# Sixteen expert half rows placed between the products that build the second weight matrix of a PEER layer

**Profile.** The page is one execution under the profiler, slowest core; times in us unless marked ns, Lnnn a source line. Parts: engine busy times, 40 slices in busy tenths (PEclk is TensorE's granted clock), DMA queues, the critical chain, the costliest instruction groups (busy, mean ns, idle before and its releaser), DMA issues.

```text
span 1880.7 us, 13797 instructions
## 1 busy us (share of the span) xinstructions
PE 1498.9 (80%) x4521; PEld 750.8 (40%) x4521; DVE 1323.4 (70%) x1813; ACT 431.3 (23%) x1158; POOL 896.4 (48%) x666
## 2 busy tenths in 40 slices
PE   5989999999999565555546566555699999899995
PEld 3434464565459321211111133332574444344442
DVE  3127888675138988888888898889775665555667
ACT  3011221120122312121212268665350000000000
POOL 0002243311005788788778878867305555443331
PEclk8999999999999767676686687777559999899998
DMA  9998998796658999999999999989409999999997
GB/s 359 363 348 312 341 352 300 299 339 215 227 192 337 371 418 419 418 419 419 419 418 419 419 383 391 387 359 409 179 1 359 413 413 413 415 414 414 415 414 282
DMA packets 164022, 666.96 MB, mean 355 GB/s; under 512 B 16432, under 2 KB 19056, under 8 KB 124784
## 3 DMA queue, kind: packets, MB, share of 16 engines
q0 software_dynamic: 92160, 486.58, 64.6%
q1 hardware_dynamic: 71792, 179.51, 25.2%
HBM read 661.74 MB, written 4.29 MB: 354 GB/s over the span
## 4 chain that ended last, share of the span: by engine, by line
PE 52%; POOL 16%; DMA 11%; DVE 11%; issue 6%; ACT 3%; SPq 1%; DVEq 0%; ACTq 0%; POOLq 0%
PE PS L1863 22%; POOL arena L560 16%; DMA arena<-in_expert_u,arena 7%; PE PS L1754 6%; PE PS L1613 6%; PE PS L1514 5%; DVE arena L1319 4%; PE PS L1495 3%; PE PS L1857 2%; PE PS L1830 2%; DMA arena<-in_expert_v 2%; DMA arena<-in_expert_v,arena 1%; PE PS L1470 1%; DMA arena<-in_w_in 1%; PE PS L1637 1%
## 5 line engine op out<-in xcount | busy, mean ns | idle before, releaser
L1319 DVE CUSTOM_DVE_ANT_0 arena<-arena 128x2048 f32<-128x2048 f32 x256 | 579.5, 2289 | 115.8 <-DMA arena<-in_expert_u,arena 114.3
L560 POOL DMA_INDIRECT arena<-in_expert_v,arena x256 | 384.0, 1500 | 389.0 <-DVE arena L1361 136.1
L1830 PE MATMUL PS<-arena 128*128 128x512 f32 x512 | 362.9, 853 | 213.8 <-DMA arena<-in_expert_v,arena 173.6
L560 POOL DMA_INDIRECT arena<-in_expert_u,arena x256 | 415.0, 1621 | 183.5 <-DVE arena L1294 89.4
L1863 PE MATMUL PS<-arena 128*128 128x512 f32 x1024 | 445.1, 597 | 12.3 <-DMA arena<-in_expert_v 11.6
L1863 PEld LDWEIGHTS PS<-arena 128*128 128x128 f32 x1024 | 195.6, 192 | 261.3 <-issue 244.4
L1830 PEld LDWEIGHTS PS<-arena 128*128 128x128 f32 x512 | 123.6, 265 | 425.6 <-DMA arena<-in_expert_v,arena 272.5
L1361 DVE SCALAR_TENSOR_TENSOR arena<-arena 128x1024 f32<-128x1024 f32 x95 | 122.0, 1285 | 109.6 <-DMA arena<-in_expert_v,arena 107.8
L1857 PE MATMUL PS<-arena 128*128 128x128 f32 (+1 forms) x512 | 107.2, 385 | 97.4 <-ACT arena L884 55.7
L1036 DVE SCALAR_TENSOR_TENSOR arena<-arena 128x1024 f32<-128x1024 f32 x120 | 161.0, 1342 | 24.7 <-DMA arena<-in_w_mod 21.8
L490 POOL DMA_DIRECT2D arena<-in_w_mod x128 | 68.6, 537 | 221.4 <-DVE arena L1036 193.1
(11 more groups left out here) (236 smaller groups left out, 1310.6 us busy)
## 6 DMA issues: line engine op xcount, KB each, us to landing
arena<-in_w_mod POOLq DMA_DIRECT2D x128, 512.0 KB, 6.9
arena<-in_expert_v SPq DMA_DIRECT2D x128, 512.0 KB, 7.9
arena<-in_w_mod SPq DMA_DIRECT2D x32, 1024.0 KB, 14.3
arena<-in_w_in SPq DMA_DIRECT2D x28, 1024.0 KB, 14.9
arena<-in_w_out SPq DMA_DIRECT2D x16, 1024.0 KB, 13.0
arena<-in_w_query SPq DMA_DIRECT2D x8, 1024.0 KB, 8.4
arena<-in_x SPq DMA_DIRECT2D x4, 1024.0 KB, 6.5
arena<-cum_rows SPq DMA_DIRECT2D x4, 1024.0 KB, 10.5
```

The source lines that it names most:

```text
L560: nc.gpsimd.indirect_dma_start(slot, None, table, bass.IndirectOffsetOnAxis(ap=rows[:, n:n + 1], axis=0),).then_inc(arrived, 16)
L1319: V.tensor_tensor_reduce(out=rows, in0=rows, in1=h2row[u // PH], scale=1.0, scalar=0.0, op0=ALU.mult, op1=ALU.add, accum_out=dots[:, u % B ...
L1830: ins = M(PS[:, b, :], diag_slot[m % DIAGS], vslot[m % V_SLOTS][:, b * NQ:(b + 1) * NQ], start=(m == 0), stop=(m == BLK - 1))
```

**Timings so far.**

- measured, median: 1879.47 us
- profiled execution, own time: 1882.49 us
- its span: 1880.7 us
- TensorE busy: 1498.9 us (80%)
- VectorE busy: 1323.4 us (70%)
- GpSimd busy: 896.4 us (48%)
- ScalarE busy: 431.3 us (23%)
- chain that ended last: PE 52%, POOL 16%, DMA 11%, DVE 11%

**Computes.**

```python
def block(tb):                                    # 128 tokens
    q = (tb @ w_query).reshape(tbn, PEER_HEADS, PEER_KEY_DIM)
    s1, s2 = ...                                  # scores against 128 + 128 keys
    v1, i1 = lax.top_k(s1, PEER_TOPK)
    v2, i2 = lax.top_k(s2, PEER_TOPK)
    cand = (v1[..., :, None] + v2[..., None, :]).reshape(...)
    top_s, pos = lax.top_k(cand, PEER_TOPK)
    idx = jnp.take_along_axis(cand_idx, pos, axis=-1)
    gate = jax.nn.softmax(top_s, axis=-1)
    u = expert_u[idx]
    v = expert_v[idx]
    act = jax.nn.gelu(jnp.einsum('td,thkd->thk', tb, u), approximate=False)
    return jnp.einsum('thk,thkd->td', gate * act, v)
x = x + gf_x * rms_norm(y_f, g_post_ffn[layer])   # y_f: both blocks' outputs
```

**Change tried.** Block 0's last 16 half rows leave the dots' phase; each second batch of block 1's scatter is followed by one of them, and the first two items are loaded among their gathers. The last unit's routing moves from behind the scatter stage to behind dots 217 and 221. In the dots' phase block 0's scatter products come three dots later than before (and ScalarE's copy of them one more). The gain rows and the residual rows are loaded from ScalarE's queue in place of SyncE's, and block 0 is closed after all items in place of after item 107, with squares and products of the closing reordered. Two of the ring's slots are swapped.

```diff
--- before.py
+++ after.py
@@ -56,15 +56,16 @@
 TILES = 4
 LAST_TILES = 4
 DIAGS = 5
-V_AT = {n: [m for m in range(BLK) if 20 + 203 * m // BLK == n] for n in range(N_DENSE)}
-H_AT, G_AT = [{n + 2 * b: b for b in range(BATCHES)} for n in (146, 150)]
-T_AT, T_MORE = 140, 216
+V_EARLY = 112
+V_AT = {n: [m for m in range(V_EARLY) if 20 + 203 * m // V_EARLY == n] for n in range(N_DENSE)}
+H_AT, OH_AT, G_AT, OUT_AT = [{n + 2 * b: b for b in range(BATCHES)} for n in (146, 150, 153, 154)]
+T_AT, T_MORE = 140, 218
 ITEMS = [x for i in range(2 * TOPK) for x in (("u", N_DENSE + i), ("pair", BLK + 2 * i))]
 ITEMS += [x for i in range(TOPK) for x in (("full", N_DENSE + 2 * i), ("full", N_DENSE + 2 * i + 1), ("pair", BLK + 4 * TOPK + 2 * i))]
 ACT_BATCHES = [b for b in range(BATCHES, 2 * BATCHES) if b % 4 == 3]
 N_RING = 4
 ROWS = [m for kind, i in ITEMS for m in {"u": [], "pair": [i, i + 1], "full": [i]}[kind]]
-GAIN_AT, CLOSE_AT = 100, 107
+GAIN_AT = 100
 TAILS, MORE_TAILS = 4, 8
 MASKED = -1e30
 LOWEST = -3.0e38
@@ -178,7 +179,7 @@
         uslot = [at(8 * s, D) for s in range(NU)]
         early = [at(k, D) for k in (112, 120, 128, 191, 104)]
         vslot = [at(64 + 4 * s, HALF) for s in range(V_SLOTS)]
-        bring = [at(k, D) for k in (152, 64, 72, 199)]
+        bring = [at(k, D) for k in (152, 199, 64, 72)]
         tile = [at(k, HALF) for k in (191, 195, 172, 178)]
         acc = at(160, D)
         G = [at(k, P * P).rearrange("p (i t) -> p i t", i=P) for k in (80, 0)]
@@ -463,11 +464,6 @@
 
             for i in range(NKEYS):
                 tile_load(i)
-                if i == NKEYS // 2:
-                    grow_load(3)
-                    sp.wait_ge(dram_out, 80)
-                    for t in range(2):
-                        sp.dma_start(x1row[t], x1_dram[t * P:(t + 1) * P, :]).then_inc(grow_in, 16)
             for i in range(2 * PARTS):
                 t, q = divmod(i, PARTS)
                 part = slice(q * D // PARTS, (q + 1) * D // PARTS)
@@ -592,10 +588,11 @@
                 slot, arrived = bring[k % N_RING], early_in[k % N_RING]
                 if k == 0:
                     pool.wait_ge(sc_ps, UNITS)
-                elif k in (1, 2):
+                elif k == 1:
+                    pool.wait_ge(idx_ready, UNITS)
+                    pool.wait_ge(slots_ps, 3)
+                elif k in (2, 3):
                     pool.wait_ge(v_used, BLK)
-                elif k == 3:
-                    pool.wait_ge(idx_ready, UNITS)
                 if k >= N_RING:
                     before, j = ITEMS[k - N_RING]
                     if before == "u":
@@ -615,7 +612,13 @@
                 gather_u(n)
                 for m in V_AT[n]:
                     gather_v(m)
-            for k in range(len(ITEMS)):
+            for m in range(V_EARLY, V_EARLY + V_SLOTS):
+                gather_v(m)
+            item_load(0)
+            item_load(1)
+            for m in range(V_EARLY + V_SLOTS, BLK):
+                gather_v(m)
+            for k in range(2, len(ITEMS)):
                 item_load(k)
 
 
@@ -906,7 +909,7 @@
                         n = u * TOPK + j
                         A(coef[:, n:n + 1], gelu[:, p, j:j + 1], ACT.Copy, scale=gate[:, p, j:j + 1]).then_inc(coef_done, 1)
                     act.wait_ge(coef_done, u * TOPK + GR * (g + 1))
-                    if g == 0 and 1 <= u < UNITS - 1:
+                    if g == 1 and 1 <= u < UNITS - 1:
                         softmax_exp(u + 1)
                     first = u * TOPK + GR * g
                     for n in range(first, first + GR):
@@ -918,19 +921,23 @@
                             coef_out(0)
                         if n == T_MORE:
                             slots_out(1)
-                        if n in G_AT:
-                            g_out(G_AT[n])
+                        if n in OUT_AT:
+                            g_out(OUT_AT[n])
                         if n in H_AT:
                             second_halves(H_AT[n])
 
             for u in range(DENSE):
                 unit(u)
             coef_out(1)
+            for m in range(V_EARLY, V_EARLY + V_SLOTS):
+                diagonal(m)
             second_halves(ACT_BATCHES[0])
             for b in range(BATCHES, 2 * BATCHES):
                 g_out(b)
-                if b + 3 in ACT_BATCHES[1:]:
-                    second_halves(b + 3)
+                if b + 4 in ACT_BATCHES[1:]:
+                    second_halves(b + 4)
+                if b % 2 and V_EARLY + V_SLOTS + (b - BATCHES) // 2 < BLK:
+                    diagonal(V_EARLY + V_SLOTS + (b - BATCHES) // 2)
             for u in range(DENSE, UNITS):
                 unit(u)
 
@@ -941,15 +948,19 @@
                 act.wait_ge(var_ready, ROOT_F + blk + 1)
                 A(fss[:, blk:blk + 1], fss[:, blk:blk + 1], ACT.Sqrt).then_inc(std_ready, 1)
 
+            act.wait_ge(tile_used, NKEYS // 2)
+            act.wait_ge(dram_out, 80)
+            nc.scalar.dma_start(Grow[3], rows_dram[KT * 3:KT * 4, :].rearrange("k p -> (k p)").unsqueeze(0).to_broadcast([P, D])).then_inc(grow_in, 16)
+            for t in range(2):
+                nc.scalar.dma_start(x1row[t], x1_dram[t * P:(t + 1) * P, :]).then_inc(grow_in, 16)
             act.wait_ge(v_used, BLK)
-            act.wait_ge(tile_used, NKEYS // 2)
             square(0, PS[:, 0:2, :].rearrange("p b n -> p (b n)"), 0)
             A(warm, ident[:, 0:1], ACT.Sqrt)
+            act.wait_ge(row_added, len(ROWS))
+            square(1, acc[:, 0:HALF], 4)
             act.wait_ge(blk_done, 1)
             square(2, PS[:, 2:4, :].rearrange("p b n -> p (b n)"), 1)
             last_root(0)
-            act.wait_ge(row_added, len(ROWS))
-            square(1, acc[:, 0:HALF], 4)
             for h in range(2):
                 act.wait_ge(right_added, h + 1)
                 part = slice(HALF + h * NQ, HALF + (h + 1) * NQ)
@@ -1320,8 +1331,8 @@
                                        scalar=0.0, op0=ALU.mult, op1=ALU.add,
                                        accum_out=dots[:, u % BUF, j:j + 1]).then_inc(u_used, 1)
 
-            keys_after = {FIRST_KEYS_AFTER: 1} | {TOPK * (r - 1) + KEYS_AFTER: r for r in range(2, UNITS)}
-            pairs_after = {FIRST_PAIRS_AFTER: 1} | {TOPK * (r - 1) + PAIRS_AFTER: r for r in range(2, UNITS)}
+            keys_after = {FIRST_KEYS_AFTER: 1, N_DENSE - 7: UNITS - 1} | {TOPK * (r - 1) + KEYS_AFTER: r for r in range(2, UNITS - 1)}
+            pairs_after = {FIRST_PAIRS_AFTER: 1, N_DENSE - 3: UNITS - 1} | {TOPK * (r - 1) + PAIRS_AFTER: r for r in range(2, UNITS - 1)}
             weights_after = {FIRST_WEIGHTS_AFTER: 0} | {TOPK * (r - 1) + WEIGHTS_AFTER: r for r in range(1, UNITS)}
 
             def one_hot(dst, a, b):
@@ -1385,7 +1396,7 @@
             def close(blk):
 
                 f = fss[:, blk:blk + 1]
-                dve.wait_ge(fsq_ready, {0: 2, 1: 5}[blk])
+                dve.wait_ge(fsq_ready, {0: 3, 1: 5}[blk])
                 n = {0: 2, 1: 3}[blk]
                 step(V.tensor_reduce(f, fsq[:, 4 * blk:4 * blk + n], AX.X, ALU.add))
                 ts(f, f, 1.0 / D, EPS, ALU.mult, ALU.add).then_inc(var_ready, 1)
@@ -1413,31 +1424,29 @@
                     pick_keys(keys_after[n])
                 if n in pairs_after:
                     pick_pairs(pairs_after[n])
-                if n in G_AT:
-                    first_halves(G_AT[n])
+                if n in OH_AT:
+                    first_halves(OH_AT[n])
             for b in range(BATCHES, 2 * BATCHES):
                 first_halves(b)
                 if b not in ACT_BATCHES:
                     second_halves(b)
-            pick_keys(UNITS - 1)
-            pick_pairs(UNITS - 1)
             for k in range(len(ITEMS)):
                 item(k)
                 if ITEMS[k] == ("u", N_DENSE + TOPK - 1):
                     weights(UNITS - 1)
-                if k == CLOSE_AT:
-                    close(0)
                 if k == GAIN_AT:
                     dve.wait_ge(fsq_ready, 1)
                     dve.wait_ge(grow_in, 96)
                     dve.wait_ge(tile_used, 100)
                     tt(grown[0][:, 0:HALF], PS[:, 0:2, :].rearrange("p b n -> p (b n)"), Grow[3][:, 0:HALF], ALU.mult)
+            dve.wait_ge(tile_used, 112)
+            tt(grown[1][:, 0:HALF], acc[:, 0:HALF], Grow[3][:, 0:HALF], ALU.mult)
+            close(0)
             for h in range(2):
                 part = slice(HALF + h * NQ, HALF + (h + 1) * NQ)
                 dve.wait_ge(blk_done, 2 + h)
                 tt(acc[:, part], acc[:, part], PS[:, 4 + h, :], ALU.add).then_inc(right_added, 1)
             dve.wait_ge(right_added, 2)
-            tt(grown[1][:, 0:HALF], acc[:, 0:HALF], Grow[3][:, 0:HALF], ALU.mult)
             close(1)
 
 
@@ -1878,6 +1887,8 @@
             coef_transpose(1)
             for b in range(BATCHES):
                 scatter(BATCHES + b)
+                if b % 2:
+                    expert_rows(V_EARLY + b // 2)
```

**Estimate beforehand.** The prediction took transfers to bound the dots' phase and the stream, and TensorE at clock 0.50 to limit the scatter stage. Its terms, -13 + 10 - 9 - 10 = -22 us, gave 1857 us, range 1837 to 1886.

**Outcome.** The edit hardly moved the run time (-0.22%).

The changed kernel took 1875.34 us (median of 19 runs, 1869.77 to 1883.83) against 1879.67 us (19 runs of the kernel before): a ratio of 0.9978, 95% interval 0.9968 to 0.9989. It is faster by 0.2%, where 1857 us (1.2% less) was forecast.

What follows compares the result with a forecast made beforehand.

Steps and rivals of the forecast that it cites:

- Sixteen half rows leave the dots' phase, -21 us: Dots' phase, taken as bound by transfers: 16 of 128 half rows (8.4 MB) leave it, saving about 21 us.
- the scatter stage's +10: Scatter stage: transfers of the moved half rows fit, their products do not; half at either clock, 10 us longer.
- The last routing among the last dots, +8 us there: Last eight dots, VectorE half busy: the routing's some 11 us of VectorE work comes in, charged at 8 us.
- -9 us behind the scatter stage: Start of the stream behind the scatter stage: it no longer waits for the last routing, saving 9 us.
- the clock to rise: Scatter stage: the half rows' products keep TensorE fed without gaps, so its granted clock rises from 0.50.
- The closing order, -10 us: End of the kernel: four items that ran behind block 0's close to 1871 us now come first, saving about 10 us.
- The gain and residual rows' new queue: Middle of the stream: removing the 18.88 us wait gives little, being mostly the transfers' own arrears; the bytes stay.
- The way to the other side: Scatter stage: clock stays at 0.50, stage grows by 55 us instead of 10, kernel about 1902 us; slower given 0.12.

**Why the prediction was wrong.**

**The main cause.** The change also moves block 0's scatter products three dots later and ScalarE's copies of them out of PSUM four dots later. The prediction's sum gave that no term at all, and this is the step that failed. It costs about 33 us: with both back in their old places and everything else of the change kept, the kernel took 1842.55 us in place of 1875.34. It is the copies: with the copies alone left late it took 1882.02 us, with the products alone left late 1838.14 us.

With one-hot buffers and PSUM buffers two deep, VectorE's batch needs the product two batches back, and that product needs the copy of the batch two before its own. ScalarE handles dots in groups of four. Put four dots later, the copy falls for every second batch into the group whose last dot VectorE finished one dot (2.3 us) ago, so VectorE waits for ScalarE's coefficients, the copy and the product: 15 waits of 2.5 us, 37.8 us between dots 144 and 223, and none with the places put back. During them it uses no rows, its slots stay full, GpSimd can't gather, and the transfers fall from a share of 1.00 to 0.91 in a stretch that they had bounded. GpSimd is held from TensorE's side as well: in TensorE's program the half rows' products stand behind the scatter product that waits for the copy, and GpSimd waits for them 36.9 us where it waited 6.3 with the places put back. The same shift put alone into the kernel before cost 15 us, as it partly took the place of 28.6 us of waits for rows there. More buffers, or places between the old and the new one, were not run.

The page Perfetto Trace Analysis of the Trainium skill (Optimization Strategy) says that the same gap repeating on the engine that should be full can mean too few buffers for the next tile. The gap here repeats, 14 of 15 times before every second batch, and by the program it needs buffers that are two deep, but the runs removed it by the place of the copy and with the same buffers.

**Sixteen half rows leave the dots' phase, -21 us: right in kind, a little small.** Moved alone into the kernel before, they let the last dot of the phase (223) start 27.7 us earlier, and the kernel took 23.4 us less. These 23.4 us stand against two terms of the prediction, this one and the scatter stage's +10, together -11. TensorE began the stream 32.4 us earlier (at 1373.4 in place of 1405.8 us), but soon lost 6.1 us there, waiting for a tile whose load the last routing, still behind the stage, had held back. Why the dots gained 27.7 and not 21 us was not run. In the changed kernel the lead was 16.7 us at dot 160 and then went to the waits above.

**The last routing among the last dots, +8 us there and -9 us behind the scatter stage: each about right, the net of -1 too small.** With the late copies and the new closing put back, from the start of dot 215 to that of dot 223 it takes 28.3 us with the routing there, and 18.8 without it where the half rows were moved alone, so 9.5 us. Behind the stage, the first item (dot 224) starts at 1369.2 us with the routing early and at 1380.0 us with it late, though dot 223 starts at 1306.5 and 1306.6 us: 10.8 us. Yet the kernel with the early routing took 11.4 us less (9.8 by the ratios to the kernel before measured beside each) where the two terms make about 1. It was already 9.6 us ahead at dot 215. The lead shows as fewer waits of VectorE for rows between dots 144 and 223, 8.0 us in place of 16.9, and of GpSimd for half rows' products, 8.6 in place of 23.0. This kernel also has ScalarE's exponential one group later, so ScalarE no longer waits for VectorE's routing in the middle of its group (32.4 us in 5 waits where the half rows were moved alone, none here or in the changed kernel). That this is where the 9.6 us come from was not run by itself.

**The scatter stage grows by 10 us: wrong, it shrank by about 4.** From its first product to its last TensorE took 65.3 us before and 61.6 after, with 16 half rows' products in it. The prediction expected the clock to rise, but then took half of the work at either clock; and +10 does not follow even from that. Its figures for the four records of a row's products were 3.4 us at 0.50 and 1.7 us at 1.00. Sixteen rows at the mean of the two are 41 us, and half of the scatter products (60.4 us busy before) at twice the clock, with 4.9 us of gaps closed, give back 20: +21, an estimate from its rows. In the run the first half row ran at 0.50 (four records, 3.41 us), the others at 1.00 (1.72 us). The eight records of a batch took 0.9 to 1.0 us in place of 1.9, and TensorE was busy 9.95 of 10 us. The page TensorE: Matmul & The Clock Gate of the Trainium skill (What's actually happening) says that the clock is either 1.2 or 2.4 GHz, by how busy the engine has been lately. The trace agrees on the two levels: 1.2 GHz (0.50) through the stage before, in which TensorE was busy 60.4 of 65.3 us with small products, and 2.4 GHz (1.00) with the half rows' products between them. Whether the wider products or the closed gaps raised it was not separated.

**The closing order, -10 us: wrong, it is worth 1.5 us, no more than the runs scatter.** Two misreadings. A piece of the chain that ended at 1855.75 us was taken for TensorE's last product; it was the last that closed block 0, and TensorE ended at 1862.6 us. And the four items behind the close were counted as pure gain, although the stream ends with its transfers. With the new order the items follow their transfers (the last wait for one ends at 1850.07 us) and are done at 1860.2 us, but closing both blocks then takes 15.5 us behind them, where before only 9.4 us followed the last item. The gain and residual rows' new queue changed nothing either, as forecast: about 465 us lie between the first full transfers (1416 and 1410 us) and the end in both kernels, and the 1.5 us include it.

**The sum.** Measured one upon the other: half rows -23.4, early routing with the exponential's and the loads' new order -11.4, closing -1.5, late copies and products +32.8 us. They are differences of successive kernels, so they add up to the whole by construction: -3.5 us against the 1878.77 us of the kernel before in those runs, -4.3 against the 1879.67 us of its 19 runs. Without the late copies the forecast of -22 us would have been too small by some 14 us: half rows and stage brought 12 more than forecast, the routing 10 more, the closing 8.5 less. These errors took up part of the 33 us that had no term. That the measured time still lies between 1837 and 1886 us is luck. The way to the other side that was named (a clock that stays at 0.50) was not the one that mattered.

**What to carry to other kernels.**

When a change shifts where one engine's copy or evacuation stands in its program, follow the ring once around: which buffer does it free, who writes it next, and how far has that engine got at this point? With two buffers and an engine that works in groups of four, four places later turned slack into a wait at every second batch, and cost 33 of the 36 us that the other parts of the change had won. Products put into a stage that has no transfers can be free on TensorE as well, as here, where its clock stood at the lower level and rose with them.

**What the runs showed of the hardware that was not expected.**

With added work the clock rose, and the added work was more than free: 32 batches of small products took 65.3 us at a granted clock of 0.50, and the same 32 with 64 records of 128x512 among them 61.6 us, nearly all at 1.00. The half rows moved alone show the same (61.3 us). A busy share of 92% (60.4 of 65.3 us) had not raised the clock before.

Totals of an engine hid all of this: VectorE was busy 1323.4 us before and 1322.4 after, and 254.62 and 256.02 us in the stretch where two of these kernels differ by 33 us.
